# A mixture-of-experts stage split into 36 whole token tiles and 6 paired half tiles in place of 38 and 5

## The chip, the core and the metric

One core of a Trainium2 chip runs one decoder layer as one launch. The metric is the device time of the launch in microseconds, and lower is better. The stretches below are counted from the first instruction of one profiled execution. TensorE is called PE in the rows, VectorE DVE, ScalarE ACT, GpSimd POOL and SyncE SP. SP issues most transfers from memory.

## The reference, cut to what matters

The layer mixes 2048 prompt tokens and 64 decode tokens (an S5 scan and a sliding-window attention, not touched here), and then sends every token through two of 16 SwiGLU experts:

```python
g_idx = jnp.argmax(g_logits, axis=-1)                          # 1 of 4 groups
top_p, top_i = lax.top_k(jax.nn.softmax(e_logits, axis=-1), 2) # 2 of its 4 experts
...
hg = jnp.einsum('td,edf->tef', xt, w_gate)      # d = 1024, f = 256
hu = jnp.einsum('td,edf->tef', xt, w_up)
act = jax.nn.silu(hg) * hu * gates[..., None]
return jnp.einsum('tef,efd->td', act, w_down)
```

The gates are zero for the 14 experts that a token does not use. So there are 2 x 2112 = 4224 pairs of a token and an expert to compute. With the inputs as the reference draws them, the 16 experts get 319, 428, 274, 261, 184, 276, 194, 226, 172, 292, 350, 336, 227, 166, 258 and 261 of them. The weights of one expert are three matrices of 1024 KB in float32: gate, up and down.

## The kernel before, in words

The function `moe` is the last stage. DVE first plans it from the counts: each expert's tokens are cut into tiles of 128 (`P`) rows. A whole tile belongs to one expert. What is left of an expert, if it is 64 rows (`HROWS`) or fewer, can be a half: a pair is a tile of 128 rows with one half on rows 0 to 63 (side 0) and another on rows 64 to 127 (side 1). The program is fixed: it always runs `NWHOLE` whole tiles and then `NPAIR` pairs, `NTILE` in all, whatever the counts are. The plan only says which tokens and which expert stand in each. Halves become whole tiles of their own as long as there is room in `NWHOLE`. The halves that are left are numbered; the first `NPAIR` of them go to side 0 of pairs 0, 1, 2, ... and the rest to side 1 of pairs 0, 1, 2, ....

From the counts above, the plan comes to 32 tiles that are whole by themselves (a remainder over 64 counts as whole) and 11 experts with a remainder of at most 64. With 38 whole tiles, 6 of the 11 become whole, and 5 halves are left: side 0 of the five pairs, and nothing on side 1.

**A whole tile** works on weights and tokens that are split into a high and a low part: three matmuls in `three_products` (L147 to L149) for each of 8 blocks of the gate and up product, and for each of 4 of the down product. DVE and ACT make the parts of the weights for each tile. On TensorE a step is: `gate_up` of tile t, `flip_x` (eight transposes) of tile t + 2, `down` of tile t - 1, `flip_a` of tile t. The weights of an expert are loaded once for its whole tiles, into one of three slots (`NSL`); a load that is not needed is skipped on a condition.

**A pair** uses plain float32: `gate_up_halves` (L3167) has 32 matmuls of 64 columns of tokens against 512 columns of weights, 16 for each side, and `down_halves` (L3181) has 16. The order of a step is the same. Before `gate_up_halves` TensorE waits for the gate and up weights of both sides of that step (semaphores `half_gu`), and before `down_halves` for their down weights (`half_d`). A pair has to load the weights of its experts anew, each of them into a room of its own. `GU_RING` says how many rooms a side has for gate and up weights (5 on side 0, 2 on side 1), `D_RING` for down weights (3 and 2). Rooms 0 of both sides and room 1 of side 1 are the three slots `wgu`; rooms 1 to 4 of side 0 are quarters of the memory that held the split weights of the whole tiles (`ex_spare`), so they become free only when the last whole tiles are done.

**The queue of SP** sets the order of the loads. It is written out by hand, and SP runs it in order: after the loads of the whole tiles it waits until the weights of the last whole tile are split (`w_split`), and issues `half_gate_up` and `half_down` (pair, side) in this order: gate and up of (0, 0), (0, 1), (1, 0), (1, 1), down of (0, 0), (0, 1), (1, 1), gate and up of (2, 0), (3, 0), (4, 0). Then follows a loop over the pairs, in which it loads later halves when a room comes free, and the rows of `x2` (17 tiles of 512 KB, the input of the residual sum) which are needed only in the last part of the program: `load_x2_past` loads tiles 9 to 12 after `gate_up_halves` of pair 0, 0 to 4 after that of pair 1, 5 to 8 after that of pair 2 and 13 to 16 after that of pair 4. Loads on side 1, and whatever is not "always" there, are skipped on a condition (`plan_h`) if the half is empty.

**The other transfers.** POOL gathers the tokens of a tile (`ex_x<-scratch_hn`) and adds the result of a tile to `scratch_acc` in memory (`store`, an indirect transfer of 512 KB; each waits for the one before). When all of these have landed, SP reads `scratch_acc` back (`load_f`, L2627), the last normalisation and the residual sum follow, and ACT issues the stores of the output.

Of the kernel before, what the change touches and what calls it, by code (L numbers as in the profile page):

```python
# [2358 lines left out]

PAIRS = 2 * (SEQ + NS)  # L2360
HROWS = P // 2
NWHOLE, NPAIR = 38, 5
NHALF, SPLIT_AT = 2 * NPAIR, NWHOLE * P
NTILE = NWHOLE + NPAIR
NSLOT = NTILE * P
# [4 lines left out]
GU_RING, D_RING = (5, 2), (3, 2)  # L2370
# [31 lines left out]
def moe(nc, T, top, lg, plan_in):  # L2402

    E16 = [P, NT, NE]
    with Stage(nc, top, "ex") as s:
# [61 lines left out]
        S = {n: s.sem(n) for n in names}  # L2467
# [31 lines left out]
        gu_rooms = [[gu_slots[:, 0, :, :]] + [spare(a, n) for n in (NWHOLE % 2, 1 - NWHOLE % 2) for a in (spare_hi, spare_lo)], [gu_slots[:, n, :, :] for n in (1, 2)]]  # L2499
        by_k = lambda a, k: a[:, :, k * DE:(k + 1) * DE]  # L2500
        d_rooms = [[d_slots[:, 0, :, :]] + [a[:, :, :] for a in wd_spare], [d_slots[:, n, :, :] for n in (1, 2)]]
        gu_of, d_of = lambda step, side: gu_rooms[side][step % GU_RING[side]], lambda step, side: d_rooms[side][step % D_RING[side]]

        @blk.sync
        def _(sp):
# [51 lines left out]
            def half_expert(step, side, always):  # L2557
                h = step + side * NPAIR
                e = sp.value_load(plan_h[0:1, 0, h:h + 1], min_val=0, max_val=NE - 1)
                return e, {} if always else {"cond": sp.value_load(plan_h[0:1, 1, h:h + 1], min_val=0, max_val=1)}  # L2560

            def half_gate_up(step, side):
                ring = GU_RING[side]
                e, there = half_expert(step, side, side == 0 and 1 <= step < ring)
                if step >= ring:
                    sp.wait_ge(S["gu_done"], NWHOLE + step - ring + 1)
                elif side or step == 0:
                    sp.wait_ge(S["w_split"], (NWHOLE + NSL) * PARTS)
                else:
                    sp.wait_ge(S["gu_done"], NWHOLE - 1 if step < 3 else NWHOLE)  # L2570
                for half, view in enumerate((gv, uv)):
                    sp.dma_start(gu_of(step, side)[:, half, :].unsqueeze(1), view[:, bass.ds(e, 1), :], **there).then_inc(S["half_gu", side, step % ring], 16)

            def half_down(step, side):
                ring = D_RING[side]
                e, there = half_expert(step, side, side == 0 and 1 <= step < ring)
                if step >= ring:
                    sp.wait_ge(S["d_done"], NSL + NWHOLE + step - ring + 1)
                elif side or step == 0:
                    sp.wait_ge(S["d_split"], 2 * NWHOLE)  # L2580
                else:
                    sp.wait_ge(S["d_done"], NSL + NWHOLE)
                sp.dma_start(d_of(step, side).unsqueeze(1), dv[:, bass.ds(e, 1), :, :], **there).then_inc(S["half_d", side, step % ring], 16)

            def load_x2_past(step, tiles):

                sp.wait_ge(S["gu_done"], NWHOLE + step + 1)
                for t in tiles:
                    load_x2(t)

            for t in range(NLOOP, NWHOLE):
                if t + AHEAD < NWHOLE:
                    gate_up_weights(t + AHEAD, (t + AHEAD) % U)
                down_weights(t, t % U)
            sp.wait_ge(S["halved"], 1)
            half_gate_up(0, 0)
            half_gate_up(0, 1)
            half_gate_up(1, 0)
            half_gate_up(1, 1)
            half_down(0, 0)  # L2600
# [5 lines left out]
            for step in range(NPAIR):  # L2606
                if step == 0:
                    half_down(1, 0)
                    half_down(2, 0)
                for side in (1, 0):  # L2610
                    if step + GU_RING[side] < NPAIR:
                        half_gate_up(step + GU_RING[side], side)
                if step == 0:
                    load_x2_past(0, range(9, 13))
                elif step == 1:
                    load_x2_past(1, range(0, 5))
                elif step == 2:
                    load_x2_past(2, range(5, 9))
                elif step == 4:
                    load_x2_past(4, range(13, NT))  # L2620
                for side in (1, 0):
                    if step + D_RING[side] < NPAIR:
                        half_down(step + D_RING[side], side)
# [594 lines left out]
def hybrid_layer(nc, T):  # L3218
    for name, (shape, dt) in SCRATCH.items():
        T[name] = nc.dram_tensor(f"scratch_{name}", shape, dt).ap()  # L3220
    early = Semaphores(nc)
    with Semaphores(nc) as top, Stage(nc, None, "kept") as kept, Stage(nc, top, "route") as route:
        lg = kept.sb("lg", [P, NT, NR])
        with Semaphores(nc) as late, Stage(nc, late, "held") as held:
            cT = held.sb("cT", [P, KD, 32])
            proj_stored = front(nc, T, early, cT)
            first = AttentionFirst(held)
            first.spare = cT
            s5(nc, T, early, cT, first, proj_stored)
            with Stage(nc, late, "mw") as weights:  # L3230
                plan = Routing()
                mw = MixingWeights(weights, plan)
                with Stage(nc, late, "aw") as passing:
                    staging = Staging(passing)
                mw.keep(weights)
                attention(nc, T, late, mw, first, early, staging)
                plan.constants(route)
                mixing(nc, T, late, mw, lg, plan, first.ident)
        moe(nc, T, top, lg, plan)
# [29 lines left out]
```

## Time and profile before

| | us |
|---|---|
| median of 3 runs | 1461.03 (1457.69 to 1469.48) |
| the profiled execution | 1462.23 |
| its span, first to last instruction | 1460.4 |
| TensorE busy in the span | 1268.3 (87%) |
| DVE busy | 1069.1 (73%) |
| ACT busy | 753.6 (52%) |

The profiled execution is 1.83 us longer than its span, and 1.2 us above the median. A time below such as 1330.28 is counted from the start of the span. Whole tiles run until about 1341, pairs from 1330 to 1397, and the rest is the end of the program. Busy shares over the whole span mix the stages; the stage of the pairs has to be read by itself.

### The profile page before, as it was taken

How to read it: one execution, taken by the hardware profiler on the slowest of the kernel's cores; microseconds unless marked ns; L12 is line 12 of the kernel's file. 1: busy time of each engine (PE TensorE's matmuls, PEld its weight loads, DVE VectorE, ACT ScalarE, POOL GpSimd, SP SyncE). 2: the span in 40 equal slices, each digit the busy share in tenths (PEclk: the TensorE clock that was granted, in tenths of full speed). 3: DMA queues.
4: the chain of work that ended last, by engine and by line, in shares of the span. 5: the costliest groups of instructions: out<-in, count | busy, mean ns of one | idle time of the engine just before them, and what ended most of it. 6: DMA issues, size and time to landing. Idle time of an engine off the chain costs nothing. (4 is left out here: it accounts for less than half of the span.)

```text
span 1460.4 us, 23246 instructions
## 1 busy us (share of the span) xinstructions
PE 1268.3 (87%) x6894; PEld 963.1 (66%) x6894; DVE 1069.1 (73%) x1980; ACT 753.6 (52%) x1609; POOL 616.1 (42%) x735
## 2 busy tenths in 40 slices
PE   5999999969898999699999998169999999999820
PEld 1688888855565656478888887048888888886300
DVE  3788878737786778557777764799999999993026
ACT  2432223213455758534444443148898899894134
POOL 1107767842232881012333221135665666564115
PEclk9999999987999989999999999579999999999975
DMA  9523444468987645324444453855989888879999
GB/s 328 154 83 127 160 159 173 151 217 315 310 283 208 183 159 162 129 100 144 144 144 146 166 163 131 310 189 144 279 250 273 242 221 260 247 184 301 374 294 356
DMA packets 111574, 305.35 MB, mean 209 GB/s; under 512 B 22884, under 2 KB 47589, under 8 KB 103758
## 3 DMA queue, kind: packets, MB, share of 16 engines
q1 hardware_dynamic: 85110, 230.90, 45.0%
q0 software_dynamic: 19360, 55.88, 16.3%
q10 hardware_dynamic: 7024, 17.60, 3.4%
q8 instruction: 38, 0.62, 0.2%
q14 instruction: 42, 0.34, 0.1%
HBM read 307.81 MB, written 97.21 MB: 277 GB/s over the span
## 5 line engine op out<-in xcount | busy, mean ns | idle before, releaser
L2943 DVE TENSOR_TENSOR ex_w_lo<-route_wgu,ex_w_hi 128x1024 fp32r<-128x1024 f32 x152 | 178.9, 1219 | 3.2 <-issue 2.4
L2671 POOL DMA_INDIRECT scratch_acc<-route_o,ex_to x43 | 83.6, 1944 | 186.6 <-DMA scratch_acc<-route_o,ex_to 108.5
L2712 ACT ACTIVATE ex_w_hi<-route_wgu 128x1024 fp32r (+1 forms) x152 | 152.8, 1065 | 6.0 <-issue 3.2
L147 PE MATMUL fr_ps_m<-fr_whi,fr_hl 128*128 128x512 f32 (+1 forms) x384 | 138.8, 362 | 1.0 <-DVE fr_wlo L657 0.5
L149 PE MATMUL fr_ps_m<-fr_whi,fr_hl 128*128 128x512 f32 (+1 forms) x384 | 136.1, 355 | 0.0
L148 PE MATMUL fr_ps_m<-fr_wlo,fr_hl 128*128 128x512 f32 (+1 forms) x384 | 136.0, 354 | 0.0
L2036 POOL TENSOR_SCALAR mx_st<-mx_st 128x1 f32<-128x1 f32 x68 | 38.7, 569 | 228.3 <-ACT mx_j L2084 128.1
L147 PE MATMUL ex_ps_h<-ex_w_hi,ex_xT 128*128 128x512 f32 x304 | 122.5, 403 | 0.2
L148 PE MATMUL ex_ps_h<-ex_w_lo,ex_xT 128*128 128x512 f32 x304 | 119.0, 391 | 0.0
L147 PE MATMUL mx_ps_m<-mw_area,mx_hT 128*128 128x512 f32 x272 | 108.9, 401 | 4.1 <-issue 2.1
L148 PE MATMUL mx_ps_m<-mw_area,mx_hT 128*128 128x512 f32 x272 | 107.3, 395 | 0.0
L149 PE MATMUL mx_ps_m<-mw_area,mx_h_lo 128*128 128x512 f32 x272 | 107.0, 394 | 0.0
L2660 POOL TENSOR_SCALAR ex_eq<-ex_x,route_rc 128x2 f32<-128x2 f32 x43 | 93.3, 2170 | 0.1
L2987 DVE TENSOR_TENSOR ex_wd_lo<-route_wd,ex_wd_hi 128x1024 fp32r<-128x1024 f32 x76 | 90.7, 1234 | 3.7 <-ACT ex_wd_hi L2730 3.4
L451 ACT ACTIVATE fr_io<-fr_ps_m,fr_st 128x512 f32<-128x512 f32 (+1 forms) x45 | 27.4, 617 | 115.2 <-PE fr_ps_m L149 115.2
L147 PEld LDWEIGHTS fr_ps_m<-fr_whi,fr_hl 128*128 128x128 f32 x384 | 72.5, 189 | 15.1 <-issue 3.1
L148 PEld LDWEIGHTS fr_ps_m<-fr_wlo,fr_hl 128*128 128x128 f32 x384 | 72.6, 189 | 10.4
L149 PEld LDWEIGHTS fr_ps_m<-fr_whi,fr_hl 128*128 128x128 f32 x384 | 72.5, 189 | 10.3
L2730 ACT ACTIVATE ex_wd_hi<-route_wd 128x1024 fp32r (+1 forms) x76 | 77.0, 1078 | 0.0
L1610 ACT ACTIVATE at_sc<-at_sc,at_nm 128x256 f32<-128x256 f32 (+1 forms) x128 | 62.7, 493 | 19.0 <-DVE at_nm L1690 18.8
L147 PEld LDWEIGHTS ex_ps_h<-ex_w_hi,ex_xT 128*128 128x128 f32 x304 | 57.4, 189 | 11.7 <-issue 0.9
L148 PEld LDWEIGHTS ex_ps_h<-ex_w_lo,ex_xT 128*128 128x128 f32 x304 | 57.6, 189 | 10.9
(549 smaller groups left out, 3482.1 us busy)
## 6 DMA issues: line engine op xcount, KB each, us to landing
route_wd<-in_w_exp_down_dram SPq DMA_DIRECT2D x47, 1024.0 KB, 12.9
route_wgu<-in_w_exp_gate_dram SPq DMA_DIRECT2D x46, 1024.0 KB, 10.8
route_wgu<-in_w_exp_up_dram SPq DMA_DIRECT2D x46, 1024.0 KB, 13.6
scratch_rec<-fr_w SPq DMA_DIRECT2D x16, 1048.0 KB, 4.1
s_rec<-scratch_rec SPq DMA_DIRECT2D x32, 524.0 KB, 5.9
scratch_proj<-fr_io SPq DMA_DIRECT2D x16, 640.0 KB, 3.0
scratch_acc<-in_zeros_dram SPq DMA_DIRECT2D x18, 512.0 KB, 5.6
fr_w<-in_w_ada_dram SPq DMA_DIRECT2D x8, 1024.0 KB, 9.1
```

The source lines that it names most:

```text
L147: nc.tensor.matmul(out, hi, w_hi, start=first, stop=False)
L148: nc.tensor.matmul(out, hi, w_lo, start=False, stop=False)
L149: return nc.tensor.matmul(out, lo, w_hi, start=False, stop=final)
L451: A(proj[:, (t + 1) % 2, c0:c0 + n], ps_m[:, c, 0:n], ACT.Copy, scale=st[:, (t + 1 if t else 0) % 4, 3:4]).then_inc(out_a, 1)
L1610: last = A(sc[:, p % 2, h, k0:], sc[:, p % 2, h, k0:], ACT.Exp, scale=-1.0, bias=nm[:, p % 2, h:h + 1], accum_out=sm[:, p % 2, h:h + 1])
L2036: last = nc.gpsimd.tensor_scalar(a[:, col + m:col + m + 1], a[:, col + m:col + m + 1], c, EPS, ALU.mult, ALU.add)
L2660: chain.then(nc.gpsimd.tensor_scalar(eq2[:, :], x[:, n, D + 2:], C["place"][:, t:t + 1], None, ALU.is_equal))
L2671: pool.indirect_dma_start(T["acc"], bass.IndirectOffsetOnAxis(to[:, t:t + 1], 0), o[:, t % 2, :], None, compute_op=ALU.add).then_inc(sem(" ...
L2712: A(w_hi[:, par, c * PW:(c + 1) * PW], wgu[:, bass.ds(slot * (KD * 2 * DE) + c * PW, PW)], ACT.Copy).then_inc(S["w_rounded"], 1)
L2730: A(wd_hi[:, k, :], wd[:, bass.ds(slot * (2 * D) + k * D, D)], ACT.Copy).then_inc(S["d_rounded"], 1)
L2943: vec.tensor_tensor(w_lo[:, par, c * PW:(c + 1) * PW], wgu[:, bass.ds(slot * (KD * 2 * DE) + c * PW, PW)], w_hi[:, par, c * PW:(c + 1) * P ...
L2987: vec.tensor_tensor(wd_lo[:, k, :], wd[:, bass.ds(slot * (2 * D) + k * D, D)], wd_hi[:, k, :].bitcast(F32), ALU.subtract).then_inc(S["d_sp ...
```

## The change

The numbers of whole tiles and pairs go from 38 and 5 to 36 and 6 (43 tiles to 42). With the counts above, 7 halves are left in place of 5: experts 0 to 5 on side 0 of pairs 0 to 5, and expert 8 on side 1 of pair 0. (Experts 5 and 8 had a whole tile for that remainder before.) The sixth pair's first side would, by its ring, use room 0, but that room is filled with `x2` after pair 0; it is sent to room 3 (`gu_rooms[0][3]`, a quarter of `ex_spare`, the room of pair 3), and its load waits for `gate_up_halves` of pair 3. It stands in SP's queue in the step of pair 3.

```diff
-NWHOLE, NPAIR = 38, 5
+NWHOLE, NPAIR = 36, 6
...
-        gu_of, d_of = lambda step, side: gu_rooms[side][step % GU_RING[side]], lambda step, side: d_rooms[side][step % D_RING[side]]
+        gu_of, d_of = lambda step, side: gu_rooms[0][3] if step == 5 and side == 0 else gu_rooms[side][step % GU_RING[side]], lambda step, side: d_rooms[side][step % D_RING[side]]
...
                 e, there = half_expert(step, side, side == 0 and 1 <= step < ring)
-                if step >= ring:
+                if step == 5 and side == 0:
+                    sp.wait_ge(S["gu_done"], NWHOLE + 4)
+                elif step >= ring:
                     sp.wait_ge(S["gu_done"], NWHOLE + step - ring + 1)
...
-                for side in (1, 0):
-                    if step + GU_RING[side] < NPAIR:
-                        half_gate_up(step + GU_RING[side], side)
+                if step + GU_RING[1] < NPAIR:
+                    half_gate_up(step + GU_RING[1], 1)
+                if step == 3:
+                    half_gate_up(5, 0)
```

SP's queue near its end, before the change, from the down load of the last pair's side 1 (L2583, skipped) to the first load of the end of the program (`scratch_x` is `x2`):

```order
L2583 ISA
L2583 DMA route_wd<-in_w_exp_down_dram 128x2x1024
L2555 DMA route_wgu<-scratch_x 128x1024 x3
L2555 DMA route_wgu<-scratch_x 64x1024
L2631 DMA route_wd<-scratch_mods 128x1024
```

The same place with the change (lines behind the edit are 2 or 3 higher):

```order
L2574 ISA
L2574 DMA ex_spare_9313<-in_w_exp_gate_dram 128x2048
L2574 DMA ex_spare_9313<-in_w_exp_up_dram 128x2048
L2559 TENSOR_LOAD ex_plan_h
L2559 ISA x2
L2560 TENSOR_LOAD ex_plan_h
L2560 ISA x2
L2585 ISA
L2585 DMA route_wd<-in_w_exp_down_dram 128x2x1024
L2555 DMA route_wgu<-scratch_x 128x1024 x3
L2555 DMA route_wgu<-scratch_x 64x1024
L2634 DMA route_wd<-scratch_mods 128x1024
```

What moved: gate and up of pair 5 (2048 KB) stand behind all loads of `x2` but the last four, and the wait ahead of them (the first ISA row) is for `gate_up_halves` of pair 3.

TensorE at the end of the pairs, before the change, from the last two matmuls of `gate_up_halves` of the last pair:

```order
L3167 MATMUL ex_ps_h<-ex_spare_9314,ex_xT_whole_9307 64x512
L3167 MATMUL ex_ps_h<-route_wgu,ex_xT_whole_9307 64x512
L3181 MATMUL ex_ps_o<-route_wd,ex_aT 64x512 x8
L3120 MATMUL ex_ps_a<-ex_ident,ex_gates 128x128 x2
L3181 MATMUL ex_ps_o<-ex_wd_spare_9309,ex_aT 64x512
L3181 MATMUL ex_ps_o<-route_wd,ex_aT 64x512
```

The same place with the change, from the end of `gate_up_halves` of pair 4:

```order
L3170 MATMUL ex_ps_h<-ex_spare_9314,ex_xT_whole_9307 64x512
L3170 MATMUL ex_ps_h<-route_wgu,ex_xT_whole_9307 64x512
L3184 MATMUL ex_ps_o<-route_wd,ex_aT 64x512 x8
L3123 MATMUL ex_ps_a<-ex_ident,ex_gates 128x128 x2
L3170 MATMUL ex_ps_h<-ex_spare_9313,ex_xT_whole_9308 64x512
L3170 MATMUL ex_ps_h<-route_wgu,ex_xT_whole_9308 64x512
```

What moved: between `flip_a` of pair 4 and its `down_halves` there is now `gate_up_halves` of pair 5, which reads `ex_spare_9313`, the room that SP fills last.

## Rows read from the trace of the kernel before

**Rows 1.** The page's slices of the span: mean busy share of the DMA engines, in tenths.

```profile
DMA  9523444468987645324444453855989888879999
```

**Rows 2.** Chain of waits, whole tiles (start us, us, what); ten steps apart.

```profile
1204.32 0.88 PE ex_ps_t L3106 x8
...
1298.34 0.88 PE ex_ps_t L3106 x8
```

**Rows 3.** Chain of waits, pairs and the stores behind them.

```profile
1330.28 7.02 PE ex_ps_h L3167 x32
...
1348.38 1.09 PE ex_ps_t L3156 x8
1349.47 3.58 PE ex_ps_o L3181 x16
1353.06 0.37 PE ex_ps_a L3120 x2
1353.43 7.02 PE ex_ps_h L3167 x32
...
1361.53 3.98 issue
1365.51 5.00 PE ex_ps_o L3181 x16
...
1388.71 3.46 PE ex_ps_o L3181 x16
...
1393.55 9.99 DMA scratch_acc<-route_o,ex_to
...
1404.30 6.12 DMA scratch_acc<-route_o,ex_to
1410.44 0.34 SPq L2627
```

**Rows 4.** Windows: length, busy PE, PEld, DVE, ACT, POOL; granted clock, DMA share, GB/s.

```profile
1310.00:1320.00 10.00, 10.00 (x50) 8.34 (x50) 9.89 (x13) 8.51 (x12) 7.73 (x8) 1.00 0.73 143
...
1350.00:1360.00 10.00, 10.00 (x50) 3.17 (x46) 0.00 (x0) 1.96 (x5) 0.92 (x4) 1.00 1.03 371
...
1421.00:1448.00 27.00, 0.00 (x0) 0.00 (x0) 20.93 (x29) 15.59 (x33) 18.94 (x9) 0.50 1.02 401
...
1365.50:1368.20 2.70, 2.69 (x8) 0.95 (x10) 0.00 (x0) 0.00 (x0) 0.00 (x0) 0.50 1.06 276
```

**Rows 5.** Timeline of SP: gate load of (0, 0), and of (0, 1).

```profile
1319.40 0.36 SPq L2572 DMA_DIRECT2D route_wgu<-in_w_exp_gate_dram  x1
...
1321.66 0.10 SPq L2572 DMA_DIRECT2D route_wgu<-in_w_exp_gate_dram  x1
```

**Rows 6.** Lines L2572, L2583, L2555: issue, landing of up(0,0), up(1,0), down(1,0), last x2(5-8).

```profile
L2572 SPq DMA_DIRECT2D route_wgu<-in_w_exp_up_dram x1: 376/376/376, 1319.9 to 1319.9; - x1
DMA to landing us min/median/max: 8.7/8.7/8.7
...
L2572 SPq DMA_DIRECT2D ex_spare<-in_w_exp_up_dram x1: 384/384/384, 1323.2 to 1323.2; - x1
DMA to landing us min/median/max: 14.6/14.6/14.6
...
L2583 SPq DMA_DIRECT2D ex_wd_spare<-in_w_exp_down_dram x1: 383/383/383, 1345.0 to 1345.0; - x1
DMA to landing us min/median/max: 20.4/20.4/20.4
...
L2555 SPq DMA_DIRECT2D ex_spare<-scratch_x x2: 1066/1068/1069, 1379.4 to 1380.5; - x2
DMA to landing us min/median/max: 17.5/17.6/17.7
```

**Rows 7.** Timeline of POOL: first and last of six stores from 1335 to 1394.

```profile
1335.45 1.60 POOL L2671 DMA_INDIRECT scratch_acc<-route_o,ex_to  x1 [8.09 <-DMA scratch_acc<-route_o,ex_to]
...
1393.55 1.57 POOL L2671 DMA_INDIRECT scratch_acc<-route_o,ex_to  x1 [9.22 <-ACT route_o L2739]
```

## The prediction, made before the changed kernel ran

> **What bounds the kernel now.** I began with the page's slices, each 36.5 us: the DMA engines are at 7 to 9 tenths through the whole tiles and at nine or more in the last four slices, from 1314 on [rows 1]. Then the chain of waits in the last part. Through the whole tiles it stays on TensorE, with one tile every (1298.34 - 1204.32) / 10 = 9.40 us [rows 2], so a whole tile is paid for by TensorE time. In the pairs the chain is still on TensorE, but with a gap of 3.98 us that ends in "issue" just before a `down_halves` [rows 3]; since matmuls are ready there, what is missing is a weight. The windows say why: from 1310 to 1320 the core moves 143 GB/s, in the pairs 371 at a DMA share of 1.03, while DVE has nothing to do [rows 4]. The third view is the time from issue to landing: up(1,0) takes 14.6 us and down(1,0) 20.4 us, landing at 1337.8 and 1365.4 [rows 6], the latter 0.1 us before the gap ends at 1365.51 [rows 3]. So the pairs run at the pace of SP's queue, which starts at 1319.4 [rows 5], or just ahead of it, and TensorE has little room: up(0,0) lands at 1328.6 [rows 6], 1.7 us before pair 0 needs it at 1330.28 [rows 3].
>
> **What TensorE saves.** Two whole tiles go: 2 x 9.40 = 18.8 us. One pair comes: transposes 1.09, down 3.58, `flip_a` 0.37, gate and up 7.02, in sum 12.06 us [rows 3]. If nothing else changed, that is 18.8 - 12.1 = 6.7 us less. The planning vectors of DVE change by two elements or so, one gather and one store of 43 go, and fewer instructions are fetched; I put these at nothing, since they lie beside TensorE's work or ahead of it.
>
> **What the loads cost.** The plan now has seven halves, not five, and each loads three matrices. That is six loads of 1024 KB more, in the stretch where the queue is full already. The whole tiles load the same 16 experts as before, so nothing is saved there. I price a load from both ends. Without competition: 401 GB/s while the end of the program reads `scratch_acc` [rows 4], which is 1.049 MB / 0.401 = 2.6 us a load. As it went in the pairs: between 1337.8 (up(1,0)) and 1398.1 (the last x2 of 5 to 8, 1380.5 + 17.6) [rows 6], eleven loads of 1024 KB and 13 of 512 KB landed, which is 17.5 loads' worth in 60.3 us, or 3.45 us each. The difference, 60.3 - 17.5 x 2.6 = 14.8 us, I put down to the stores of POOL in that time, five and a half (the first and the last are in [rows 7]): 2.7 us each. That split is a choice; it makes the extra loads cheaper than 3.45, since their stores do not multiply with them.
>
> The Trainium skill's page "DMA: Bandwidth & Descriptors" (section Specifications) gives 358 GB/s as the limit of one core at the memory. The trace does not agree: [rows 4] have 371 and 401. By the page a load would take at least 2.9 us and the six 17.6 us, 2 us more than by the rows; I go by the rows.
>
> **Where TensorE waits then.** I keep the clock of the old trace for the pairs, and take the 18.8 us off at the end: SP's start at 1319.4 hangs on the split of the last whole tile, and moves with it.
>
> 1. Pair 0. The load of side 1 was skipped before (0.10 us of issue against 0.36 [rows 5]); now expert 8 stands there, and its gate and up are issued second, before those of (1, 0). They land where (1, 0) landed, at 1337.8. `gate_up_halves` of pair 0 waits for both sides, so it starts 1337.8 - 1330.3 = 7.5 us late. Behind it TensorE holds up the `down` of the last whole tile, and so the wait of SP ahead of down(1,0); the queue has eight loads to move by then, so SP loses nothing.
> 2. Pair 1. down(1,0) has three loads more ahead of it: between 1365.4 + 3 x 2.6 = 1373.2 and 1365.4 + 3 x 3.45 = 1375.8. I take 1375. It is wanted at 1361.5 + 7.5 = 1369.0, so the old gap of 4.0 us becomes one of 6.
> 3. Pair 5. After that `down_halves` (5.00 us, ended at 1380) follow 0.37 + 7.02 + 1.09 (pair 3), 3.58 + 0.37 + 7.02 (pair 4) and 3.46 + 0.37, so gate and up of pair 5 are wanted at 1403.5. They are the last in the line: behind up(1,0) come 17.5 + 6 = 23.5 loads' worth (down of pairs 0 to 4 and of side 1 of pair 0, gate and up of 1 to 5, down of 5, and 13 of `x2`). With six stores in that time they land at 1337.8 + 23.5 x 2.6 + 6 x 2.7 = 1415.1. The gap is 11.6 us. It is not the new room that delays them: the wait for `gate_up_halves` of pair 3 is over near 1388, with four or more loads still ahead in the queue.
>
> **The end of it.** From 1415.1: gate and up of pair 5 take 7.02 + 1.42. The 1.42 is what `down_halves` after the old gap took longer (5.00 against 3.58 [rows 3]); the granted clock there was 0.50, the 1.2 GHz level, for 2.7 us, and TensorE had waited for 4 us before it [rows 4]. Then `down_halves` of pair 4, 3.46; from its end to the store 1.38 (1388.71 + 3.46 to 1393.55), so the store of pair 4 goes out at 1428.4. In the old trace this next-to-last store took 9.99 us beside loads of `x2`, the last one 6.12 us with nothing beside it [rows 3]. The last four of `x2` are now queued right behind up(5,0), and land near 1420. So I take 6.12 for both, with the 0.76 us between them: 1428.4 + 6.12 + 0.76 + 6.12 = 1441.4, and SP starts `load_f` there. Before, it was 1410.4. The sum: 1441.4 - 1410.4 - 18.8 = +12.2 us. What follows is the same work. Put by terms: -18.8 + 12.1 of TensorE's work, +7.5 + 2 + 11.6 of new waits, about +1.4 of slower clock, -3.9 of a quicker store, and the rest is rounding. On the profiled execution (1462.23) that is 1474.4; on the median of the runs (1461.03) it is 1473.2 us, 0.8% slower, and this is my forecast.
>
> Its own bounds: with each extra load at 2.6 us and no store more, up(5,0) lands at 1398.1 + 6 x 2.6 = 1413.7, +10.8; with 3.45 us for each, at 1418.8, +15.9. One store less or a shorter start takes some 3 us off. So 1469 to 1478.
>
> **The rivals.**
> - *TensorE's saving comes through* (faster). If the queue had room, the end would come by the work alone: -6.7 us, 1454.3, or some 10 with the quicker store. For it: TensorE is busy in 87% of the span, and the loads could start earlier in time. Against: up(5,0) would have to land by 1396 or so, and 23.5 loads at 2.6 us behind 1337.8 make 1399 even with no store beside them. 8%.
> - *Only the first wait counts* (no slower than +7). The loads of pair 5 are asked for a whole pair later than `x2`, and if transfers of different destinations are served side by side and not in line, they need some 15 us from an issue near 1393, and the gap falls to 5 us: about +5, 1466. For it: landing times of neighbours in the queue overlap. Against: in [rows 6] each lands behind the one issued before it, down to x2. 15%. The same time holds if the seventh half were not loaded at all, that is, if the change did not do what it says: three loads less, 8 to 10 us, +2 to +4. The counts speak against that.
> - *Slower by more than 1%.* Loads at 3.45 us throughout (1418.8), the slow clock in two stretches, and the next-to-last store still beside `x2` at 9.99 us: 15.9 + 3.9 + 1.4 = +21, 1482. It decides from the point at which the last `x2` land after 1428. 20%.
> - My forecast holds the other 57%, and a quarter of that lies above 14.6 us.
>
> **How the numbers follow.** One per cent is 14.6 us, which is about what a measurement of this kernel can tell from no change (its three runs span 11.8 us). Faster by over 1%: 1%. Slower by over 1%: the 20% and a part of the forecast's upper end, 34%. Within 1%: 65%. The range reaches down to the second rival and up to the third: 1460 to 1483.
>
> **What would show it.** In the profile after: whole tiles still 9.40 us; a gap of about 7 us ahead of the first matmuls of pair 0, with the up load of (0, 1) landing at its end; a gap of about 6 us ahead of `down_halves` of pair 1; the longest, 11 to 12 us, ahead of `gate_up_halves` of pair 5, ended by the up load into `ex_spare`; DMA shares of 1.0 from the first load of the pairs to that point; and the two last stores at about 6 us each. The prediction is wrong if the gap ahead of pair 5 is under 5 us, which would mean that the queue is faster than its landings say, or if gaps stand in the whole tiles, where I put none: expert 8 now has one whole tile, as expert 4 had before, and the loads behind such a tile have 9.40 us less, with DMA engines at 8 tenths.

## The result and the profile after

The changed kernel takes 1471.93 us (median of ten runs) against 1459.43 us for the kernel before, timed alternately on the same chip. The ratio is 1.0071, 95% interval 1.0052 to 1.0090: 0.7% slower, or 7.6 to 13.1 us (the medians alone give +12.5). One of the ten runs of the changed kernel took 4230.17 us and is left out of the ratio; the other nine lie between 1467.27 and 1473.38 us. The forecast was 1473.2 us, +12.2.

The profiled execution took 1468.79 us (span 1467.0), only 6.6 us more than that of before. The two profiles differ ahead of the change as well: the first transposes of the whole tiles stand at 957.00 us here and at 962.50 us in the kernel before. In the profiles below that moment lies between 954.5 and 965.9 us, with nearly the same code ahead of it, so I count from it. The whole tiles, from there to the moment at which pair 0 is wanted (1308.87 here, 1330.28 before), take 351.87 us against 367.78, which is -15.9. From there to `load_f` it is 108.18 us against 80.16, which is +28.0. Together the stage is 12.1 us longer; behind `load_f` nothing differs (49.95 us against 49.96).

In the stage of the pairs the page's slices of the changed kernel, 36.7 us each, differ from [rows 1] in two places: slice 36 (1284 to 1320), in which the loads of the pairs now begin, goes from seven tenths to eight, and the last but one (1394 to 1430) from nine to six, since little is left to load there.

```profile
DMA  9423444468997654324444446557989798889969
```

The chain of waits of the changed kernel, pairs and last stores (start us, us, what), answers to [rows 3]:

```profile
1300.65 15.13 DMA route_wgu<-in_w_exp_up_dram
...
1315.92 9.98 PE ex_ps_h L3170 x32
...
1350.14 3.15 issue
1353.29 6.63 PE ex_ps_o L3184 x16
...
1360.29 7.02 PE ex_ps_h L3170 x32
...
1383.17 7.00 issue
1390.17 8.70 PE ex_ps_h L3170 x32
1398.87 3.45 PE ex_ps_o L3184 x16
...
1403.70 6.29 DMA scratch_acc<-route_o,ex_to
...
1410.74 6.24 DMA scratch_acc<-route_o,ex_to
...
1417.05 0.34 SPq L2630
```

Three gaps stand where one stood. Ahead of pair 0 the chain has left TensorE for a load, the up load of (0, 1), issued at 1300.65, which was skipped before [rows 5]. TensorE's timeline puts 7.05 us down to that load, so pair 0 was wanted at 1308.87. The second gap, 3.15 us ahead of `down_halves` of pair 1, is the old one, not longer but a little shorter than its 3.98 us [rows 3]. The third, 7.00 us ahead of `gate_up_halves` of pair 5, is ended by the last weights in SP's line. That is seen in the landings of two loads of SP, down(1,0) and up(5,0):

```profile
L2585 SPq DMA_DIRECT2D ex_wd_spare<-in_w_exp_down_dram x1: 383/383/383, 1329.9 to 1329.9; - x1
...
DMA to landing us min/median/max: 23.3/23.3/23.3
...
L2574 SPq DMA_DIRECT2D ex_spare<-in_w_exp_up_dram x1: 399/399/399, 1377.8 to 1377.8; - x1
...
DMA to landing us min/median/max: 9.9/11.1/12.2
```

Down(1,0) lands at 1353.2 and up(5,0), with the 12.2 us of the slower of the two loads, at 1390.0; 0.1 to 0.2 us later each gap ends. SP's timeline gives the first load of the pairs, and gate(5,0):

```profile
1297.55 0.36 SPq L2574 DMA_DIRECT2D route_wgu<-in_w_exp_gate_dram  x1
...
1377.38 0.35 SPq L2574 DMA_DIRECT2D ex_spare<-in_w_exp_gate_dram  x1
```

Counted from the first, down(1,0) lands 55.6 us behind; the gap ahead of pair 5 ends 92.6 us behind.

The windows of the gaps and of the matmuls behind them (columns as in [rows 4]) show the queue full and the clock down:

```profile
1308.87:1315.92 7.05, 0.00 (x1) 0.03 (x1) 2.79 (x3) 3.06 (x5) 2.45 (x4) 0.69 1.01 373
1315.92:1321.92 6.00, 6.00 (x16) 1.98 (x18) 0.00 (x0) 0.00 (x0) 1.03 (x1) 0.51 1.04 358
1353.29:1357.29 4.00, 4.00 (x10) 1.35 (x12) 0.00 (x0) 0.00 (x0) 0.00 (x0) 0.50 1.03 421
1309.00:1377.38 68.38, 58.31 (x252) 22.48 (x254) 6.40 (x11) 14.26 (x29) 12.77 (x21) 0.88 1.03 382
1383.17:1390.17 7.00, 0.00 (x1) 0.03 (x1) 0.00 (x0) 1.04 (x3) 1.59 (x1) 0.75 1.02 401
1390.17:1393.17 3.00, 3.00 (x8) 1.09 (x10) 0.00 (x0) 0.00 (x0) 0.00 (x0) 0.50 1.02 280
1393.57:1398.87 5.30, 5.30 (x28) 2.00 (x26) 0.00 (x0) 0.00 (x0) 0.00 (x0) 1.00 0.39 113
```

In both long gaps TensorE has nothing to do while the DMA share is 1.01 and 1.02, and from the first of them to the issue of gate(5,0) it is 1.03. Behind each gap the granted clock is near 0.50 at first, the 1.2 GHz level. Soon after up(5,0) has landed the share falls to 0.39, and the last two stores take 6.2 to 6.3 us each.

### The profile page after: what moved, and what is told of

It reads as the page before. It is cut to its first block and busy times, and to the rows that moved or that the text cites. A ratio compares the mean times of both kernels' runs of the same rounds, so it can differ in the third digit from the quotient of the medians.

```text
span 1467.0 us, 23062 instructions
## 1 busy us (share of the span) xinstructions
PE 1267.1 (86%) x6860; PEld 950.7 (65%) x6860; DVE 1049.4 (72%) x1960; ACT 739.2 (50%) x1591; POOL 602.4 (41%) x730
## 5 line engine op out<-in xcount | busy, mean ns | idle before, releaser
L2946 DVE TENSOR_TENSOR ex_w_lo<-route_wgu,ex_w_hi 128x1024 fp32r<-128x1024 f32 x144 | 169.4, 1219 | 3.6 <-ACT ex_w_hi L2715 3.5
L2674 POOL DMA_INDIRECT scratch_acc<-route_o,ex_to x42 | 80.3, 1911 | 211.3 <-ACT route_o L2742 112.5
L2715 ACT ACTIVATE ex_w_hi<-route_wgu 128x1024 fp32r (+1 forms) x144 | 144.7, 1064 | 5.8 <-issue 3.2
L147 PE MATMUL ex_ps_h<-ex_w_hi,ex_xT 128*128 128x512 f32 x288 | 117.0, 406 | 0.0
L148 PE MATMUL ex_ps_h<-ex_w_lo,ex_xT 128*128 128x512 f32 x288 | 114.1, 396 | 0.0
L2990 DVE TENSOR_TENSOR ex_wd_lo<-route_wd,ex_wd_hi 128x1024 fp32r<-128x1024 f32 x72 | 85.5, 1229 | 5.5 <-ACT ex_wd_hi L2733 5.4
L2663 POOL TENSOR_SCALAR ex_eq<-ex_x,route_rc 128x2 f32<-128x2 f32 x42 | 81.1, 1932 | 0.1
L3020 DVE SCALAR_TENSOR_TENSOR ex_gates<-ex_gates,ex_ps_h 128x256 f32<-128x256 f32 x42 | 17.4, 415 | 82.8 <-ACT ex_gates L2723 82.5
L2733 ACT ACTIVATE ex_wd_hi<-route_wd 128x1024 fp32r (+1 forms) x72 | 72.8, 1075 | 0.2 <-issue 0.2
L1610 ACT ACTIVATE at_sc<-at_sc,at_nm 128x256 f32<-128x256 f32 (+1 forms) x128 | 62.7, 493 | 17.2 <-DVE at_nm L1690 17.0
L148 PEld LDWEIGHTS ex_ps_h<-ex_w_lo,ex_xT 128*128 128x128 f32 x288 | 54.5, 189 | 11.6
## 6 DMA issues: line engine op xcount, KB each, us to landing
route_wgu<-in_w_exp_gate_dram SPq DMA_DIRECT2D x45, 1024.0 KB, 11.8
```

The source lines that it names most:

```text
L147: nc.tensor.matmul(out, hi, w_hi, start=first, stop=False)
L148: nc.tensor.matmul(out, hi, w_lo, start=False, stop=False)
L1610: last = A(sc[:, p % 2, h, k0:], sc[:, p % 2, h, k0:], ACT.Exp, scale=-1.0, bias=nm[:, p % 2, h:h + 1], accum_out=sm[:, p % 2, h:h + 1])
L2663: chain.then(nc.gpsimd.tensor_scalar(eq2[:, :], x[:, n, D + 2:], C["place"][:, t:t + 1], None, ALU.is_equal))
L2674: pool.indirect_dma_start(T["acc"], bass.IndirectOffsetOnAxis(to[:, t:t + 1], 0), o[:, t % 2, :], None, compute_op=ALU.add).then_inc(sem(" ...
L2715: A(w_hi[:, par, c * PW:(c + 1) * PW], wgu[:, bass.ds(slot * (KD * 2 * DE) + c * PW, PW)], ACT.Copy).then_inc(S["w_rounded"], 1)
```

## The experiments

Four theories are named in what was expected. **Q**, mine: the pairs go at the pace of SP's queue, and a load more or less there moves every later landing. **F**, its rival: transfers are served side by side, and only the first wait, ahead of pair 0, counts. **R**: pair 5 is late because of its room in the old ring, whose loads SP may issue only late. **L**, formed when the profiles showed it: the vectors of the plan changed their size, so the tiles of the whole experts' inputs and split weights start 32 bytes lower, and that costs TensorE time. Each kernel was timed against the kernel before on the same chip, whose medians there were 1460.97 (first four), 1460.53 (next four) and 1458.56 us (last two). The changed kernel was not timed on those chips, so "less than the changed kernel" compares medians of two chips. Beside it stands the stage in the profiles, one of each kernel, from the first transposes of the whole tiles to `load_f`: 447.94 us in the kernel before, 460.05 in the changed kernel.

**e1_no_seventh.** The changed kernel without the three loads of the seventh half; SP counts up their semaphores itself.

```
                 if side:
+                    sp.sem_inc(S["half_gu", side, step % ring], 32)
+                    return
```

(The same with `half_d` and 16 for down.)

> The changed kernel, but the three loads of the seventh half (side 1 of pair 0) are left out and their semaphores raised by SP, so that half's tokens are computed with other weights. The room of pair 5, its wait and the order of the queue stay. Theory Q (the pairs run at the pace of SP's queue, each load costs 2.6 to 3.45 us wherever it stands): the wait ahead of pair 0 (7.05 us with the change) goes to 0 or 1, up(5,0) lands 8 to 10 us earlier, but TensorE arrives there 10 to 13 us earlier too, so the wait ahead of pair 5 stays at 7 or grows to 10; in all 8 to 10 us less than the changed kernel. Theory F (only the late first load and the slow clock after it count, the rest of the queue has room): the wait ahead of pair 5 goes under 3 us, in all 12 to 16 us less.

Measured: 1467.05 us, ratio 1.0039 (1.0015 to 1.0063), 4.9 us less than the changed kernel (stage 455.37, 4.7 less), where 8 to 10 were expected. The two intervals overlap, so the time alone does not decide; the gaps do. The chain of waits:

```profile
1344.69 6.94 issue
1351.63 6.34 PE ex_ps_o L3190 x16
...
1381.22 8.13 issue
1389.35 9.69 PE ex_ps_h L3176 x32
```

The gap ahead of pair 0 is gone, and those ahead of pairs 1 and 5 grew from 3.15 and 7.00 to 6.94 and 8.13 us, since TensorE now comes to them earlier. The gap ahead of pair 5 ends 87.5 us behind the first load of the pairs (at 1301.85) instead of 92.6: 1.7 us for each of three loads. That is Q's pattern, at two thirds of my price for a load. F, by which the gap ahead of pair 5 goes under 3 us, is refuted.

**e2_x2_behind.** The changed kernel with nine loads of `x2` moved behind gate and up of pair 5 in SP's line.

```
-                elif step == 1:
-                    load_x2_past(1, range(0, 5))
-                elif step == 2:
-                    load_x2_past(2, range(5, 9))
+                elif step == 3:
+                    load_x2_past(1, range(0, 5))
+                    load_x2_past(2, range(5, 9))
```

> The changed kernel with nine of the 17 loads of x2 (tiles 0 to 4 and 5 to 8, 4.5 MB) moved in SP's queue from the steps of pairs 1 and 2 to behind gate and up of pair 5. The room and its wait for pair 3 stay as they are. Theory Q: up(5,0) has 4.5 loads' worth less ahead of it and is held only by its issue (some 10 us behind the gate and up of pair 3), so the wait ahead of pair 5 falls from 7.0 to 0 to 2 us, and the slower clock behind it (1.7 us) with it; the next-to-last store meets x2 again (up to 3.9 us back); 4 to 8 us less than the changed kernel. Theory R (the new room and its wait for pair 3 make the load late): the wait ahead of pair 5 stays at 6 to 7 us, the time within 2 us of the changed kernel's.

Measured: 1468.51 us, 1.0047 (1.0027 to 1.0067), 3.4 us less than the changed kernel (stage 456.82, 3.2 less), where 4 to 8 were expected. The intervals overlap here too. The chain, SP's view of waits, the issue of gate(5,0), and one window:

```profile
1378.94 3.97 issue
1382.90 9.41 PE ex_ps_h L3169 x32
```

```profile
SPq L2585 <- PE ex_ps_o L3183: 16.1, 2, 9.4
```

```profile
1373.26 0.36 SPq L2574 DMA_DIRECT2D ex_spare<-in_w_exp_gate_dram  x1
```

```profile
1365.00:1370.00 5.00, 5.00 (x26) 1.69 (x24) 0.00 (x0) 1.65 (x4) 0.84 (x1) 1.00 0.04 9
```

The gap ahead of pair 5 fell from 7.00 to 3.97 us. So the bytes of `x2` ahead were worth 3 of the 7 us, and without them something else is late: SP's own line. The queue has run empty (DMA share 0.04 from 1365 to 1370), while SP stands at a down load until `down_halves` of pair 2 has freed a slot (until 1367.7); it then passes the loads that are skipped, and issues gate(5,0) only at 1373.26. This does not mean that SP's waits cost 4 us in the changed kernel. There gate(5,0) went out even later, at 1377.38, but the queue was full up to then (1.03) and on to the landing. The wait for pair 5's own room, which R names, was over with `gate_up_halves` of pair 3, at 1363.1 here and at 1367.3 in the changed kernel, ten microseconds ahead of the issue in both. So neither theory holds as it stood: the bytes come first, as Q says, and with some of them gone the waits in SP's line do, but not the one of R.

**e3_before_plus3.** The kernel before, with the three loads of the empty side 1 of pair 0 always made: three loads more, no pair more.

```
-                e, there = half_expert(step, side, side == 0 and 1 <= step < ring)
+                e, there = half_expert(step, side, (side == 0 and 1 <= step < ring) or (side == 1 and step == 0))
```

> The kernel before (38 and 5) with the three loads of side 1 of pair 0 always made, although that half is empty: three loads of 1024 KB more, no TensorE work more or less. Theory Q: a wait of 6 to 8 us ahead of pair 0, one of 4 to 7 ahead of the down product of pair 1, in all 8 to 12 us more than the kernel before. Rival: the loads fit into room that the queue has, and the time stays within 3 us.

Measured: 1466.19 us, 1.0040 (1.0019 to 1.0061), +5.2 (stage 455.89, +7.95), where 8 to 12 were expected. The chain:

```profile
1318.46 16.32 DMA route_wgu<-in_w_exp_up_dram
...
1334.92 8.45 PE ex_ps_h L3167 x32
...
1367.60 3.51 issue
1371.11 5.35 PE ex_ps_o L3181 x16
```

The gap ahead of pair 0 appears (7.96 us in TensorE's timeline), and the one ahead of pair 1 stays at 3.51. That gap ends 54.7 us behind the first load (1316.41), 46.1 in the kernel before [rows 3, 5]: 2.9 us a load. From pair 0 wanted (1326.92) to `load_f` (1415.32) it is 88.4 us against 80.2. So half of the added loads, without any of the rest of the change, bring its first gap and some 5 to 8 us.

**e4_seventh_in_pair3.** The changed kernel with the seventh half on side 1 of pair 3 instead of pair 0.

```
-ts(side, half_no, NPAIR - 0.5, 1.0 - NHALF, ALU.is_ge, ALU.mult)
+ts(side, half_no, NPAIR - 0.5, 1.0 - NHALF + 6.0, ALU.is_ge, ALU.mult)
-                h = step + side * NPAIR
+                h = NPAIR + (step - 3) % NPAIR if side else step
```

> The changed kernel with the seventh half on side 1 of pair 3 in place of pair 0: the same seven halves and the same loads, but its gate and up stand behind those of pair 4 in SP's queue and ahead of x2 0 to 4. (The numbering holds for up to nine halves, enough for these inputs.) Theory Q: the wait ahead of pair 0 goes (0 to 1 us), but up(5,0) is as far back in the queue as before and lands within 3 us of where it landed, counted from the first load of the pairs (92.6 us behind it), so the wait ahead of pair 5 grows to 14 to 18 us and the time stays within 3 us of the changed kernel's. Theory F: the wait ahead of pair 5 stays near 7 and the time falls by 9 to 11 us.

Measured: 1477.72 us (median of four runs), 1.0102 (1.0054 to 1.0150), 5.8 us more than the changed kernel (stage 465.67, 5.6 more), where at most 3 were expected. There is no gap ahead of pair 0, but one of 8.14 us ahead of `down_halves` of pair 1, one of 11.74 us ahead of pair 3, and one of 3.86 us ahead of pair 5:

```profile
1350.70 20.22 DMA route_wgu<-in_w_exp_up_dram
...
1371.05 8.78 PE ex_ps_h L3170 x32
...
1395.69 3.86 issue
```

Taking the first gap away won nothing: it came back, larger, where the moved load is now awaited. The last of them ends 96.9 us behind the first load (1302.66). I had expected the delay at pair 5 and it fell on pair 3; F is refuted a second time.

**e5_layout.** The changed kernel with 32 bytes more in the unused tile `gap`, so that the inputs and split weights lie where they lay before.

```
-s.sb("gap", [P, 16])
+s.sb("gap", [P, 24])
```

> The changed kernel with 32 bytes more in an unused gap, which puts the tiles behind the planning vectors (x, xT, x_lo, wd_lo, w_lo) back at the addresses that they had before; the change's shorter vectors had moved them down by 32 bytes. Nothing else differs. Theory L (the address makes the matmuls of the whole tiles slower): a whole tile goes from 9.48 us back to 9.36 to 9.40, 36 x 0.08 to 0.12 = 3 to 4.3 us less than the changed kernel; the waits in the pairs stay. Rival (the 9.48 us have another cause, such as the shorter program or the state of the chip): no difference beyond 1 us in the whole tiles.

**e8_before_shifted.** The reverse: the kernel before with 32 bytes less (`[P, 8]`).

> The kernel before with 32 bytes less in the unused gap, which gives x, xT, x_lo, wd_lo and w_lo the addresses of the changed kernel. Nothing else differs. Theory L: a whole tile takes 9.46 to 9.48 us, and the time is 38 x 0.08 to 0.12 = 3 to 4.5 us longer than the kernel before. Rival: no difference.

Measured: e5 1468.53 us, 1.0066 (1.0046 to 1.0087), stage 458.49; e8 1461.93 us, 1.0011 (0.9992 to 1.0030), stage 451.26. The chain through the whole tiles, of the changed kernel (30 tiles between the two rows, 9.48 us each):

```profile
1001.68 0.90 PE ex_ps_t L3109 x8
...
1286.03 0.91 PE ex_ps_t L3109 x8
```

Of e5 (30 tiles, 9.37 us each):

```profile
1000.60 0.89 PE ex_ps_t L3109 x8
...
1281.63 0.91 PE ex_ps_t L3109 x8
```

Of e8 (29 tiles, 9.48 us each):

```profile
1003.64 0.90 PE ex_ps_t L3106 x8
...
1278.52 0.90 PE ex_ps_t L3106 x8
```

One group of matmuls (count, busy us, mean ns), first of e5, then of e8:

```profile
L148 PE MATMUL ex_ps_h<-ex_w_lo,ex_xT 128*128 128x512 f32 x239 | 93.2, 390 | 0.0
```

```profile
L148 PE MATMUL ex_ps_h<-ex_w_lo,ex_xT 128*128 128x512 f32 x237 | 93.6, 395 | 0.0
```

L holds in the trace in both directions: 0.11 us a tile. The other profiles agree: between 1000 and 1280 us this group has a mean of 395 ns in all five kernels with the lower addresses (the changed kernel, e1, e2, e4, e8) and of 390 or 391 in all seven with the old ones. The whole tiles of e5 take 348.2 us (-3.7) and those of e8 370.6 (+2.8). In the time it is not resolved: e8's interval includes no change, and e5, whose pairs took 110.3 us against 108.2, gave back part of its gain there.

**e6_before_down_first.** The kernel before, with down(1,0) and down(2,0) ahead of gate and up of pairs 3 and 4.

```
             half_gate_up(2, 0)
+            half_down(1, 0)
             half_gate_up(3, 0)
+            half_down(2, 0)
             half_gate_up(4, 0)
...
-                if step == 0:
-                    half_down(1, 0)
-                    half_down(2, 0)
```

> The kernel before (38 and 5) with the down weights of pairs 1 and 2 put ahead of gate and up of pairs 3 and 4 in SP's queue; the same loads and tiles. Theory Q: down(1,0) has four loads less ahead of it, the wait of 3.98 us ahead of the down product of pair 1 and the slow clock behind it (1.42 us) go, and no other wait takes their place: 4 to 5.5 us less than the kernel before. Rival: gate and up of pair 3 or 4 become late in turn, or the stores at the end meet more x2, and the time stays within 2 us.

Measured: 1456.02 us, 0.9981 (0.9953 to 1.0010), stage 447.04, 0.9 less than before: 4 to 5.5 less were expected, and no gain is resolved. The old gap of 3.98 us is gone. A new one of 5.75 us stands ahead of the last `down_halves`, and the chain now runs over eight stores of POOL, one behind the other, of which the last two are

```profile
1384.16 9.12 DMA scratch_acc<-route_o,ex_to
...
1394.22 8.79 DMA scratch_acc<-route_o,ex_to
```

So a 4 us gap was removed, and what was late next were the stores beside the loads.

**e7_due_order.** The changed kernel with e5's addresses, the seventh half in pair 3, pair 5 in a room of the first ring, and the loads in the order in which they are needed, `x2` last but for five of its tiles, which stand ahead of the last down load.

```
             half_gate_up(2, 0)
+            half_down(1, 0)
             half_gate_up(3, 0)
+            half_down(2, 0)
             half_gate_up(4, 0)
+            half_gate_up(2, 1)
+            half_gate_up(3, 1)
+            half_gate_up(5, 0)
...
-                if step == 5 and side == 0:
-                    sp.wait_ge(S["gu_done"], NWHOLE + 4)
```

> 36 whole tiles and 6 pairs with the addresses of before, the seventh half on side 1 of pair 3, pair 5's first side in its ring room 0, and SP's queue in the order in which TensorE needs the loads, all x2 behind the weights (numbering for up to nine halves, enough for these inputs; the bytes are those of the changed kernel). Theory Q: with 16 to 19 loads ahead of pair 5, at 3 us each, no wait ahead of a pair is over 2 us, the pairs take some 87 us from the end of the whole tiles to the first load of the end of the program in place of 108, and the time falls 18 to 25 us below the changed kernel's, that is 8 to 14 below the kernel before. Rival (the queue's total is too long whatever its order): the waits come back in another place, and the time is at best that of the kernel before.

Measured: 1460.17 us, 0.9995 (0.9975 to 1.0014), 11.8 us less than the changed kernel (stage 448.48, 11.6 less), where 18 to 25 were expected. One gap is left, 11.88 us ahead of pair 3:

```profile
1323.74 26.72 DMA route_wgu<-in_w_exp_up_dram
...
1350.60 8.94 PE ex_ps_h L3167 x32
```

Fifteen loads landed in 58.0 us behind the first issue (1292.60), 3.9 us each, where I had reckoned with 3. This gap, with the 1.9 us that the matmuls behind it take longer, is as large as what the gain falls short by (6 to 13 us).

**e9_seventh_last.** As e7, but with all of `x2` behind the weights, and halves past the sixth go to side 1 of the last pair first, so that a seventh has nearly the whole stage to arrive.

```
+            back = sd[:, :].rearrange("p (k t) -> p k t", k=2)
+            ts(back, half_no, -4.0, 2.0 * NHALF - 1.0, ALU.mult, ALU.add)
+            ts(side, half_no, NPAIR - 0.5, None, ALU.is_ge, ALU.bypass)
+            tt(side, side, back, ALU.mult)
...
-                h = step + side * NPAIR
+                h = NHALF - 1 - step if side else step
```

> As the kernel in the order of due times (36 and 6, the addresses of before, pair 5 in its ring room, x2 behind all weights), but halves past the sixth go to side 1 of the last pair first (half 6 to pair 5, 7 to pair 4, and so on; all twelve have a place), so that the seventh half's weights are due last. Two short DVE instructions more in the planning. Theory Q: at the 3.9 us a load that the run with the seventh half in pair 3 showed, 19 loads land 73 us behind the first, and pair 5 needs them at 72: its 11.9 us ahead of pair 3 and the slow clock behind them (1.9 us) go, 0 to 3 us come back ahead of pair 5, and the time is 10 to 13 us below that run's, 8 to 12 below the kernel before. Rival: the queue only shifts its delay once more, and the wait ahead of pair 5 is 8 us or more, with the time within 4 us of the kernel before.

Measured: 1454.85 us, 0.9977 (0.9956 to 0.9999), stage 444.66. The only gap is 4.25 us, ahead of pair 5, which now waits for both its halves:

```profile
1357.25 19.22 DMA route_wgu<-in_w_exp_up_dram
...
1376.60 9.38 PE ex_ps_h L3170 x32
```

The load that ends it landed 73.2 us behind the first (1303.42), as expected. The gain on the kernel before, 3.7 us (3.3 by the stage, and the interval ends just short of no change), is under the 8 to 12 that I expected, and that on e7, 5.3 us, under the 10 to 13; in its profile the last two stores still took 9.33 and 9.57 us beside `x2`.

**e10_36_5.** The kernel before with 36 whole tiles and still five pairs, at its own addresses; ten halves are room enough for these inputs, not for every routing.

```
-NWHOLE, NPAIR = 38, 5
+NWHOLE, NPAIR = 36, 5
...
-s.sb("gap", [P, 16])
+s.sb("gap", [P, 32])
```

> 36 whole tiles and 5 pairs with the addresses of before and the queue as it stood before: the seven halves and 21 loads of the changed kernel without its sixth pair (side 1 of pairs 0 and 1 holds the last two; enough room for these inputs, not for all). Theory Q: the waits ahead of pair 0 (7 us) and of the down product of pair 1 (4 to 9 us, with gate and up of (1, 1) ahead as well) stay as in the changed kernel, the one ahead of pair 5 goes with the pair, with its 12 us of TensorE work: 14 to 20 us less than the changed kernel, 4 to 10 below the kernel before. Rival (the sixth pair's own work and room cost nothing beside the loads): within 4 us of the changed kernel.

Measured: 1454.88 us, 0.9968 (0.9946 to 0.9989), 17 us less than the changed kernel (stage 443.99, 16.1 less), where 14 to 20 were expected. It has the changed kernel's seven halves, with all six of the added loads, and the two tiles less, but no sixth pair:

```profile
1346.98 2.80 issue
1349.78 8.78 PE ex_ps_h L3166 x32
...
1359.65 5.07 issue
1364.71 4.97 PE ex_ps_o L3180 x16
```

With a gap of 7.61 us ahead of pair 0 these three gaps make 15.5 us, against 17.2 in the changed kernel. So here two whole tiles less and seven halves come out at a small gain, the six loads and their gaps included. Of the 16.1 us by which the changed kernel's stage is longer, 12.1 are TensorE's work on the sixth pair and 3.4 the shifted tiles. What else differs (longer gaps, the slower clock and a quicker store) nearly cancels.

## Why the prediction was right, step by step

**Direction and size.** The stage became 12.1 us longer in the profiles, predicted 12.2; the medians differ by 12.5, the ratio says 7.6 to 13.1. But the terms were not each that good:

- *Whole tiles*, predicted -18.8, measured -15.9. The two tiles went, and would have brought 19.6 (367.78 - 348.2, the whole tiles of e5). What I had put at nothing, the new lengths of the plan's vectors, moved the tiles by 32 bytes and made each of the other 36 longer: (351.87 - 348.2 in e5) = 3.7 us. "Whole tiles still 9.40 us" was wrong.
- *A pair*, 12.06: as predicted.
- *Pair 0*, predicted 7.5, measured 7.05, with the load named. e1 takes this gap away, and e3 makes it in the kernel before, each with three loads alone.
- *Pair 1*, predicted 6, measured 3.15. The landing was right to a tenth: 55.6 us behind the first load, predicted 1375 - 1319.4 = 55.6. What failed is when it was wanted: I kept the full clock after the first gap, and TensorE came 2.96 us later because `gate_up_halves` of pair 0 took 9.98 us, not 7.02.
- *Pair 5*, predicted 11.6, measured 7.00. Up(5,0) landed 92.6 us behind the first load by the end of the gap, predicted 95.7, and TensorE wanted it 85.6 behind, predicted 84.1 (83.9 if my terms are added rightly: they come to 1403.3, not 1403.5). So the queue was 3.1 us quicker than I had priced it and TensorE some 1.5 us later. Most of the 3.1 may be one store: I had counted six in that time, and POOL issued five between the landing of up(0,1) at 1315.8 and that of up(5,0). These 74.2 us, with 23.5 loads' worth at 2.6, leave 2.6 us for each of five stores, near my 2.7; that is a sum, not a test.
- *The clock*, predicted 1.4 in one new place, measured 2.96 + 1.63 + 1.68 = 6.3 in three, each over the same matmuls before: 9.98 - 7.02, 6.63 - 5.00 and 8.70 - 7.02. It cost less than it looks, since where a later landing sets the end, TensorE's slower work only eats its own next wait.
- *The next-to-last store*, predicted -3.9, measured 6.29 - 9.99 = -3.7.

For the pairs: 12.06 + 7.05 + (3.15 - 3.98) + 7.00 + 6.3 - 3.7 = 27.9 of the 28.0 measured, predicted 31.0. The 3 us too much there and the 3 us too little in the whole tiles cancelled, so the closeness of the total is partly luck: the mechanism was as told, but two of its terms, the whole tiles and the gap ahead of pair 5, were off by 3 and 4.6 us.

**What the runs say of the reasons.** That an extra load in the full queue delays what is behind it is shown by e1 (1.7 us a load taken away) and e3 (2.9 us a load added), and that the delay only moves from one wait to the next by e4 and e7. My 2.6 us lies inside that spread; a price averaged over a stretch with its stores (3.9 us in e7) is higher. The sentence "It is not the new room that delays them" holds: the wait for that room was over ten microseconds ahead of the issue, with the queue full. But it left out how near the next limit was. With nine loads of `x2` gone from the line, e2 still has 4 of the 7 us, because SP's down loads, taken in order and each with its wait, then hold the loads of pair 5. I had looked at the wait of pair 5's own room alone. One reading of the slices was too even: [rows 1] show five tenths in the first two slices of the whole tiles (949 to 1022), not seven to nine; nothing else hangs on it.

**The rivals.** TensorE's saving did not come through: the three gaps alone are 17.2 us, where one of 3.98 stood. "Only the first wait counts" is refuted by e1 and e4. The slower one (+21) did not come, since `x2` had landed before the last stores. The faster way was there, but in another kernel: with the order of the loads rewritten, e9 brings the same 36 tiles and six pairs 17 us below the changed kernel (15.4 by the stages) and 3.7 us below the one before (3.3).

In the prediction I set 358 GB/s, from the Trainium skill's page "DMA: Bandwidth & Descriptors", section Specifications, against 371 and 401. The same page says below the table in its section "Measured (HBM→SBUF, 128 partitions, SWDGE, issued from GpSimd)" that 358 is the share of a core while its neighbour streams too, and that a core alone reached 425 GB/s. This kernel ran on one core, and its windows go with that: those of the two long gaps have 373 and 401 GB/s, and the one behind the second gap 421. The 17.6 us that I worked out from 358 was not the right reading of the page.

**Left open.** Which of the shifted tiles costs the 5 ns a matmul was not tried. Why the start of the stage moves by some ten microseconds from run to run was not looked into; it is why medians are needed here, and why the stages are compared and not the spans. That SP's waits cost the changed kernel nothing, since its queue was full, is argued from the DMA share; no run took them away alone.

## What to carry to other kernels

A change of tile counts has two bills: the compute that it saves, and the transfers that it adds in the stage where the queue is already full; price each there, by landing behind the first load of that stage, and check when the compute comes to want it, slow clock included. Where loads go through one queue, put them in the order of need, and look at every wait of the issuing engine that stands ahead of a late load, not only at the load's own. When a planning vector changes its length, look whether big tiles behind it have moved.

## What the runs showed of the hardware

- A shift of inputs and split weights by 32 bytes in SBUF changed the mean of the 128x512 matmuls in one group from 390 to 395 ns, and a whole tile from 9.37 to 9.48 us, in both directions (e5, e8), with all twelve profiles in line.
- After 7.05 us without matmuls the granted clock was 0.51, the 1.2 GHz level, in the next 6.0 us of busy TensorE; after the 3.15 us gap it was 0.50 in the next 4.0 us. `gate_up_halves` after a gap took 8.45 (e3) to 10.08 us (e2) instead of 7.02.
- A 512 KB accumulating store took 8.8 to 13.2 us beside loads (the eight of e6's chain; 9.99 in [rows 3]) and 6.2 to 6.3 us with the queues nearly empty (the last two of the changed kernel).
- SP's loads and POOL's stores together moved 421 GB/s in a window of 4.0 us of the changed kernel.
